# Gathers of 32 slots by four tokens, with the slot on the partition, in the expert stage of a one-core transformer block

### What does this kernel compute?

```python
def peer_ffn(h, wq, sub_keys, u_tab, v_tab):
    def block(xb):                                   # 128 tokens
        q = (xb @ wq).reshape(128, 8, 2, 128)
        s = jnp.einsum('thpd,hpnd->thpn', q, sub_keys)
        s1, i1 = lax.top_k(s[:, :, 0], 16)
        s2, i2 = lax.top_k(s[:, :, 1], 16)
        ...                                          # top 16 of the 16 x 16 sums -> eid, top_s
        g = jax.nn.softmax(top_s, axis=-1)
        a = jax.nn.gelu(jnp.einsum('td,thkd->thk', xb, u_tab[eid]))
        return jnp.einsum('thk,thkd->td', g * a, v_tab[eid])
    return lax.map(block, h.reshape(4, 128, 1024)).reshape(1, 512, 1024)
# x = x + g2 * peer_ffn(h2, ...)
```

### What does the change do?

A gather now takes 32 slots of each of four tokens: partition 32q + i holds slot 32g + i of token 32q + m. The expert numbers and gates of a tile are turned for this in 32 by 32 blocks by VectorE once all four quarters are there. The h2 row that each partition needs is made once for four steps, by TensorE with selectors (a column of the identity, broadcast) in four 32-row groups into one bank, two halves, each copied by ScalarE. The V product has a stationary operand of 128 by 32, nonzero in the columns of the four tokens, and writes 256 channels for each of four column groups; 32 steps make a region of 32 tokens, and x is added from a second half of the same bank. The whole front of the first tile is run before the first step. The sub-keys come transposed from the host and are loaded once for each tile into a buffer shared with the attention's.

```diff
# GpSimd, each gather
-                if t % (2 * PK) == 0:
-                    pool.wait_ge(experts_ready, t // (2 * PK) + 1)
+                if r == 0:
+                    pool.wait_ge(experts_ready, j + 1)
...
+                at = 32 * (r % 4) + token_of(r // 4)
                 pool.indirect_dma_start(
                     uvbuf[t % NB], None, peer_uv[0],
-                    bass.IndirectOffsetOnAxis(ap=eid[:, j % 2, r:r + 1], axis=0),
+                    bass.IndirectOffsetOnAxis(ap=eidT[:, j % 2, at:at + 1], axis=0),
                 ).then_inc(uv_landed[t % NB], 16)
...
# TensorE
+            def make_row(n, half):
+                if 2 * n + half >= 1:
+                    pe.wait_ge(h_copied, 2 * n + half)
...
+                for q in range(4):
+                    rows = slice(32 * q, 32 * q + 32)
+                    at = 32 * q + token_of(m)
+                    last = mm(H[rows, :], ident[rows, at:at + 1].broadcast_to([32, 32]),
+                              front[rows, 1 + j % 2, half * 512:(half + 1) * 512], start=True, stop=True)
+                last.then_inc(h_made, 1)
...
             for s in range(NT * SLOTS):
-                    if r == 0 and j >= 1:
-                        pe.wait_ge(fin_ready, j)
-                    pe.wait_ge(diag_ready, m + 1)
-                    pe.wait_ge(uv_landed[m % NB], 16 * (m // NB + 1))
-                    for half in range(2):
-                        last = mm(acc[half][:, :], diag[:, m % 2, :], vbuf[m % NB][:, half * 512:(half + 1) * 512],
-                                  start=(r == 0), stop=(r == SLOTS - 1))
+                n, g = divmod(s, 4)
+                k = s // 32
+                if g < 2 and n + 1 < 32 * NT:
+                    make_row(n + 1, g)
+                if s % 32 == 0 and k >= 2:
+                    pe.wait_ge(fin_ready, k - 1)
+                pe.wait_ge(lhs_ready, s + 1)
+                pe.wait_ge(uv_landed[s % NB], 16 * (s // NB + 1))
+                for c4 in range(4):
+                    last = mm(acc[k % 2][32 * c4:32 * c4 + 32, 0:256], lhs[:, g % 2, n % 8, :],
+                              vbuf[s % NB][:, 256 * c4:256 * c4 + 256], start=(s % 32 == 0), stop=(s % 32 == 31))
+                last.then_inc(v_used, 1)
+                if s % 32 == 31:
...                                        # x of the region's 32 tokens into acc[k % 2][:, 256:512]
# ScalarE, each step
                 fn(gel[:, at:at + 1], dots[:, at:at + 1], ACT.Gelu).then_inc(gelu_done, 1)
-                fn(wts[:, at:at + 1], gel[:, at:at + 1], ACT.Copy, scale=gates[:, j % 2, r:r + 1]).then_inc(wts_ready, 1)
-                fn(diag[:, s % 2, :], ident, ACT.Copy, scale=wts[:, at:at + 1]).then_inc(diag_ready, 1)
+                fn(lhs[:, g % 2, r8, r8:32:8], gmask[:, 32 * g + token_of(n % 32), :], ACT.Copy,
+                   scale=gel[:, at:at + 1]).then_inc(lhs_ready, 1)
+                if g < 2 and n + 1 < 32 * NT:
+                    copy_row(n + 1, g)              # hrow[:, n % 2, half] <- H, 128 x 512
# VectorE, each step: the dot product with in1=hrow[:, n % 2, :] in place of front[:, 1 + j % 2, :]
# order of the pieces
-            for i in range(SPLIT):
+            for i in range(PIECES):
                 front_piece(0, i)
...
-                if j == 1 and n < SPLIT:
-                    s_at = 58 + (SLOTS - 8 - 58) * sum(WEIGHT[:n]) // sum(WEIGHT[:SPLIT])
-                else:
-                    s_at = SLOTS * j - 8 + SLOTS * (sum(WEIGHT[:n]) - sum(WEIGHT[:SPLIT])) // sum(WEIGHT)
+                s_at = SLOTS * (j - 1) + 1 + (SLOTS - 12) * sum(WEIGHT[:n]) // sum(WEIGHT)
```

More of the change, by code:

```diff
@@ L71, in constants @@
     out[:, C_HK + 8:C_HK + 16] = 1.0
+    out[:, C_QUAD:C_QUAD + 4] = p // 32 == np.arange(4)[None, :]
     for g, w in enumerate(WIN):
@@ L105, in hymba_block @@
         widx = sb("widx", [P, NT, 8])
-        skT = sb("skT", [P, 16, P])
+        shared = sb("shared", [P, 16, P])
+        skT = shared
+        flat = shared[:, :, :].rearrange("p b n -> p (b n)")
         tile_in = sb("tile_in", [P, 3, SEQ])
         front = sb("front", [P, 4, D])
-        gate2 = sb("gate2", [P, D])
+        gate2 = sb("gate2", [P, 256])
+        hrow = sb("hrow", [P, 2, D])
+        lhs = sb("lhs", [P, 2, 8, 32])
+        gmask = sb("gmask", [P, SLOTS, 4])
+        fin = sb("fin", [P, 2, 256])
         odd_x = sb("odd_x", [P, D])
         cst = sb("cst", [P, NCST])
-        bias = sb("bias", [P, 512])
-        score = sb("score", [P, 512])
+        score = flat[:, 1024:1536]
+        bias = flat[:, 1536:2048]
         lg = sb("lg", [P, 2, 512])
-        pr = sb("pr", [P, 2, 512])
+        pr = flat[:, 0:1024].rearrange("p (a n) -> p a n", a=2)
         prT = sb("prT", [P, 2, 512])
@@ L127, in hymba_block @@
         csel = sb("csel", [P, 2, 32])
-        eid = sb("eid", [P, 2, SLOTS], U32)
-        gates = sb("gates", [P, 2, SLOTS])
+        eid = sb("eid", [P, SLOTS], U32)
+        eidT = sb("eidT", [P, 2, SLOTS], U32)
+        gates = sb("gates", [P, SLOTS])
+        gatesT = sb("gatesT", [P, SLOTS])
         dots = sb("dots", [P, DB])
         gel = sb("gel", [P, DB])
-        wts = sb("wts", [P, DB])
-        diag = sb("diag", [P, 2, P])
         A = [bank("A0"), bank("A1")]
         T = [bank("T0"), bank("T1")]
-        B = [bank("B0"), bank("B1")]
+        B = bank("B")
+        H = bank("H")
         acc = [bank("acc0"), bank("acc1")]
@@ L143, in hymba_block @@
         attT = prT[:, 1, :]
+        wk = prT[:, 1, :]
         hT = ring[:, 4:8, :].rearrange("p a n -> p (a n)").rearrange("p (k t) -> p k t", k=KT)
@@ L194, in hymba_block @@
         xt_loaded = [sem(f"xt_loaded{b}") for b in range(2)]
-        out_saved = sem("out_saved")
+        out_saved = [sem(f"out_saved{b}") for b in range(2)]
         kidx_twice = sem("kidx_twice")
@@ L262, in hymba_block @@
         gelu_done = sem("gelu_done")
-        wts_ready = sem("wts_ready")
-        diag_ready = sem("diag_ready")
+        lhs_ready = sem("lhs_ready")
+        h_made = sem("h_made")
+        h_copied = sem("h_copied")
+        gmask_ready = sem("gmask_ready")
+        lhs_zero = sem("lhs_zero")
+        region_done = sem("region_done")
         fin_ready = sem("fin_ready")
@@ L355, in keys_of, with token_of @@
             return (j + 1) * P
+        def token_of(i):
+            return 4 * (i % 8) + i // 8
         behind = {}
-        late_at = (6, 12, 18, 24, 28, 32, 36, 40, 44, 48, 52, 56)
-        for n in range(SPLIT, PIECES):
-            behind[late_at[n - SPLIT]] = [(0, n)]
         for j in range(1, NT):
             for n in range(PIECES):
-                if j == 1 and n < SPLIT:
-                    s_at = 58 + (SLOTS - 8 - 58) * sum(WEIGHT[:n]) // sum(WEIGHT[:SPLIT])
-                else:
-                    s_at = SLOTS * j - 8 + SLOTS * (sum(WEIGHT[:n]) - sum(WEIGHT[:SPLIT])) // sum(WEIGHT)
+                s_at = SLOTS * (j - 1) + 1 + (SLOTS - 12) * sum(WEIGHT[:n]) // sum(WEIGHT)
                 behind.setdefault(s_at, []).append((j, n))
@@ L409, in _ @@
             for half in range(2):
-                for row, at in ((gate1[half], 2 * D), (gate2[:, half * 512:(half + 1) * 512], 5 * D)):
-                    sp.dma_start(row, ada_b[0:1, at + 512 * half:at + 512 * half + 512].broadcast_to([P, 512])).then_inc(gate_bias_in, 16)
+                sp.dma_start(gate1[half], ada_b[0:1, 2 * D + 512 * half:2 * D + 512 * half + 512].broadcast_to([P, 512])).then_inc(
+                    gate_bias_in, 16)
+            for c4 in range(4):
+                sp.dma_start(gate2[32 * c4:32 * c4 + 32, :],
+                             ada_b[0:1, 5 * D + 256 * c4:5 * D + 256 * c4 + 256].broadcast_to([32, 256])).then_inc(gate_bias_in, 16)
             for n in range(5, 8):
@@ L451, in _ @@
             sp.wait_ge(modcol_ready, 12)
+            sp.wait_ge(wout_gated, 2)
             load_wq(3)
@@ L462, in _ @@
             for j in range(NT):
[L463 to L466, removed]
+                for R in range(4):
+                    k = 4 * j + R
+                    sp.wait_ge(fin_ready, k + 1)
+                    for c4 in range(4):
+                        sp.dma_start(out[0, j * P + R:(j + 1) * P:4, 256 * c4:256 * c4 + 256], fin[32 * c4:32 * c4 + 32, k % 2, :]).then_inc(out_saved[k % 2], 16)
+                    if R == 2 and j + 2 < NT:
+                        load_queries(j + 2)
                 if j + 2 < NT:
                     load_x(j + 2)
-            sp.wait_ge(out_saved, 16 * NT)
+            for b in range(2):
+                sp.wait_ge(out_saved[b], 16 * 4 * 2 * NT)
         @block.gpsimd
@@ L696, in front_piece @@
                     if b == 0 and 1 <= g <= 4:
+                        if g == 1:
+                            pe.wait_ge(sk_in, 16 * (j + 1))
                         n = 4 * j + g - 1
@@ L735, in _ @@
                     qi_block(b)
-            for s in range(NT * SLOTS):
[L737 to L741, removed]
-                    if r == 0 and j >= 1:
```

(121 more changed lines are left out.)

59 lines of the change are left out of this document (24 added, 35 removed).

### What does the profiler show before the change?

How to read it: one execution, slowest core, us unless ns; L and a number is a source line. 1 busy time by engine, 2 the same in 40 slices (tenths; PEclk the granted TensorE clock), 3 DMA queues, 4 the chain that set the end, 5 groups by cost and what they waited for, 6 DMA issues and landing times.

```text
span 1825.1 us, 16047 instructions
## 1 busy us (share of the span) xinstructions
PE 1464.7 (80%) x4357; PEld 697.8 (38%) x4357; DVE 1152.0 (63%) x2868; ACT 660.4 (36%) x1851; POOL 607.3 (33%) x530
## 2 busy tenths in 40 slices
PE   3985886788777898888888988778988887777776
PEld 2452455443223454422343544222434543222222
DVE  6578834376674568768555588686545888444444
ACT  3111021233338233343833343336633333333332
POOL 0044301233332332334334323333344333434332
PEclk8997888999899998999999999999999998999999
DMA  9753344888897897999999998999899988999997
GB/s 342 268 200 127 135 154 174 325 349 345 338 366 300 311 355 297 351 360 417 360 338 380 384 341 317 352 361 394 339 350 399 343 331 341 384 411 408 416 417 322
DMA packets 105984, 602.44 MB, mean 330 GB/s; under 512 B 10264, under 2 KB 12392, under 8 KB 40360
## 3 DMA queue, kind: packets, MB, share of 16 engines
q0 software_dynamic: 73728, 536.90, 75.2%
q1 hardware_dynamic: 29416, 61.63, 9.3%
q10 hardware_dynamic: 2752, 2.88, 0.4%
HBM read 596.27 MB, written 4.98 MB: 329 GB/s over the span
## 4 chain that ended last, share of the span: by engine, by line
PE 36%; DMA 28%; DVE 17%; ACT 10%; issue 7%; POOL 1%; SPq 0%; DVEq 0%; ACTq 0%
DMA ring<-in_peer_uv,eid 26%; PE acc L747 21%; PE A L569 5%; DVE ring L1237 4%; PE B L714 3%; PE A L676 3%; DVE wq_sb L981 2%; ACT diag L915 2%; ACT L909 2%; ACT wts L911 2%; ACT L849 1%; ACT gel L909 1%; POOL ring L505 1%; DMA wq_sb<-in_peer_wq 1%; PE acc L728 1%
## 5 line engine op out<-in xcount | busy, mean ns | idle before, releaser
L747 PE MATMUL acc<-ring,diag 128*128 128x512 f32 x2048 | 1021.1, 635 | 265.0 <-ACT diag L915 258.7
L1237 DVE SCALAR_TENSOR_TENSOR ring<-ring,front 128x1024 f32<-128x1024 f32 x512 | 620.7, 1223 | 460.5 <-DMA ring<-in_peer_uv,eid 458.7
L505 POOL DMA_INDIRECT ring<-in_peer_uv,eid x512 | 543.8, 1062 | 1057.2 <-PE acc L747 953.0
L747 PEld LDWEIGHTS acc<-ring,diag 128*128 128x128 f32 x2048 | 377.7, 198 | 831.2 <-ACT diag L915 479.1
L909 ACT ACTIVATE gel<-dots 128x1 f32<-128x1 f32 x512 | 102.9, 201 | 672.6 <-DVE ring L1237 671.6
L915 ACT ACTIVATE diag<-cst,wts 128x128 f32<-128x128 f32 x512 | 205.5, 401 | 110.7 <-PE acc L747 95.6
L911 ACT ACTIVATE wts<-gel,gates 128x1 f32<-128x1 f32 x512 | 150.8, 295 | 16.6
L714 PEld LDWEIGHTS B<-front,wq_sb 128*128 128x128 f32 x1024 | 123.9, 194 | 38.0 <-issue 21.5
L714 PE MATMUL B<-front,wq_sb 128*128 128x128 f32 x1024 | 125.3, 277 | 16.3 <-DMA wq_sb<-in_peer_wq 16.3
L569 PE MATMUL A<-ring 128*128 128x512 f32 x128 | 57.9, 609 | 1.2 <-DVE ring L1001 1.2
L569 PE MATMUL A<-front,ring 128*128 128x512 f32 x128 | 58.6, 612 | 0.0
(11 more groups left out here) (177 smaller groups left out, 1027.0 us busy)
## 6 DMA issues: line engine op xcount, KB each, us to landing
wq_sb<-in_ada_w SPq DMA_DIRECT2D x8, 2048.0 KB, 11.0
wq_sb<-in_peer_wq SPq DMA_DIRECT2D x4, 2048.0 KB, 14.7
ring<-in_peer_uv,eid POOLq DMA_INDIRECT x512, 7.9
ring<-in_ada_w SPq DMA_DIRECT2D x2, 2048.0 KB, 13.0
front<-in_ada_w SPq DMA_DIRECT2D x2, 2048.0 KB, 14.1
ring<-in_w_in SPq DMA_DIRECT2D x2, 2048.0 KB, 8.5
front<-in_w_in SPq DMA_DIRECT2D x2, 2048.0 KB, 10.0
wout_sb<-in_w_out SPq DMA_DIRECT2D x1, 4096.0 KB, 24.1
```

Of the source, the lines that this page charges most:

```text
L505: pool.indirect_dma_start(uvbuf[t % NB], None, peer_uv[0], bass.IndirectOffsetOnAxis(ap=eid[:, j % 2, r:r + 1], axis=0),).then_inc(uv_land ...
L747: last = mm(acc[half][:, :], diag[:, m % 2, :], vbuf[m % NB][:, half * 512:(half + 1) * 512], start=(r == 0), stop=(r == SLOTS - 1))
L1237: v.scalar_tensor_tensor(out=buf, in0=buf, scalar=1.0, in1=front[:, 1 + j % 2, :], op0=ALU.mult, op1=ALU.mult, accum_out=dots[:, s % DB:s ...
```

### What were the times without the change?

| | |
|---|---|
| median of the runs | 1827.86 us |
| profiled execution, its own time | 1826.9 us |
| its span | 1825.1 us |
| PE busy | 1464.7 us (80%), 4357 matmul instructions |
| VectorE busy | 1152.0 us (63%) |
| ScalarE busy | 660.4 us (36%) |
| GpSimd busy | 607.3 us (33%) |
| gather queue, share of the 16 DMA engines | 75.2%, 536.90 MB |
| granted TensorE clock, mean | 0.945 of full speed |
| chain that ended last | PE 36%, DMA 28%, VectorE 17%, ScalarE 10% |

### What was predicted before the run?

The prediction took the gather stage as the bound, set by transfers, with PE nearly as tight beside front work. It summed 1828 + 48 (start) + 60 (TensorE) - 35 (accumulator hand-offs) = 1900 us, range 1680 to 2000.

### Did it help?

The kernel now needs 2.6% less time.

The kernel takes 1780.22 us (median of four runs, 1775.69 to 1786.67) against 1826.72 us (median of four, the three of before and one more): 0.974 of the time, 95% interval 0.969 to 0.978. The profiled execution took 1786.67 us, its span is 1784.9 us. I had forecast 1900 us.

What follows compares the result with a forecast made beforehand.

Steps and rivals of the forecast that it cites:

- five units in place of eight, 1.25 us: V product of a step: only the second pass of one column group overlaps the first of the next, 1.25 us.
- +60 us: Steps with front work: TensorE at 2.5 us a step, not 2.0, costs 4 to 6% of 1200 us, 50 to 70.
- the sign: Whole kernel: predicted slower, 1900 us from 1828; chances slower 0.52, faster 0.36, within 1% 0.12.
- PE would want 211 of 200 us between 1300 and 1500 us: Stretch with front work: 68 steps become 170 us of PE, the other 41 us stay, more than it has.
- the start: Before the first gather: all four expert groups must be finished, three more than before, about 45 to 50 us later.
- the floor: Gather steps: no fewer bytes per gather, so the transfers keep 2.49 us as the least a step takes.
- the hand-off of the accumulators: Late accumulator hand-offs vanish and give back 20 to 40 us.
- the rival: Gather steps: all four groups run fully at once, PE about 1.1 us, transfers alone set 1670 to 1700 us; faster 0.36.

### Why was the prediction wrong?

**The main cause.** The kernel takes 1780.2 us in place of 1826.7 us because a relief of TensorE and a smoother start of the tiles outweigh a new order of the front pieces that costs time. Measured one after another: the new order alone, on the old data path and with the queries loaded early, takes 1859.1 us against 1828.3 us of the kernel before in the same series (+31 us); with half of the V product left out as well (channels 512 to 1023) it takes 1807.6 us (-51 us); the changed kernel takes 1780.2 us (-27 us). The last difference is put down to the tile start by traces alone, where steps 0 to 8 of tiles 1 to 3 are 27 us shorter in sum; no run shows it by itself. The relief comes from the four column groups running at once: with the V matmuls of the changed kernel put into a single column group (in 30 of 32 steps, so that channels 256 to 1023 are left out of the output) the kernel took 1880.9 us, 101 us more than the changed kernel and 2.8% more than the kernel before.

**Wrong: only neighbouring passes of two column groups overlap, "five units in place of eight, 1.25 us".** I had priced a step at 2.5 us of TensorE, 1.25 us for the V product and half of 2.5 us for the h2 rows, against 2.0 us before, and so put TensorE into the sum with +60 us. This was the step that turned the sign: with the -51 us that half of the V product was worth in place of the +60 us, the sum 1828 + 48 - 51 - 35 gives 1790 us. At the full clock the eight V passes took 0.64 us, and 1.91 us when put into one group. The eight passes of an h2 row half took 1.06 us, not 2.5 us. So a step costs 0.64 + 1.06/2 = 1.2 us of TensorE at the full clock. I had reasoned that both passes of an fp32 matmul stand one behind the other in the queue and so keep the next group waiting. The records show four passes starting within 21 ns and the other four 0.24 us later, again within 21 ns; they don't name the group of a pass, and I take the two sets for the first and the second passes. The Trainium skill, TensorE: Matmul & The Clock Gate, section "The mechanism" (under "What overlaps and what doesn't"), from which I had started, says that starts and ends never leave the program's order, and the recorded starts and ends do rise in that way here; that the passes of a group must hold up the next was my own inference. The section "Measured speedup vs the span model" of the same page has 3.07 times for four row groups; here four column groups gave 1.91 / 0.64 = 3.0 times.

**Wrong with it: PE would want 211 of 200 us between 1300 and 1500 us.** It was busy 134.6 us, for 73 gathers in place of 68. The tiles with front work, for which the +60 us stood, took 79 us less, 57 us of it in tile 0, most of which is the order's doing (below).

**Right in kind, too small: the start.** I put the wait for three more quarters of the expert numbers at 45 to 50 us, about 15 us each of VectorE; the first gather came 59 us later. The second quarter's numbers came 23.5 us after the first's, since PE did the last query projections ahead of its scores, and the third's 19.8 us after that, with PE waiting 8.1 us for a load of query weights. Only the fourth's came 14.9 us later, as priced.

**Right: the floor.** I had kept 2.49 us a step, set by the transfers, as the least that a step can take. The last tile, which has no front work beside it, ran at 319.4 us / 127 steps = 2.51 us a step, DMA share 1.01, in the changed kernel, and at 2.52 us with the V passes in one group.

**Right in size, without a reason given: the hand-off of the accumulators,** 20 to 40 us in the sum. Steps 0 to 8 of tiles 1 to 3 took 3.56, 3.75 and 3.39 us each before and 2.69, 2.71 and 2.54 us after, 22 us in all, with some relief of TensorE in it; against the old data path in the new order with half of the V product it is 27 us. Both are read from traces.

**Wrong in the rival: 1670 to 1700 us if all groups ran at once.** They did, and the time was 1780 us, since I let every step run at 2.55 us once TensorE was free (and 512 x 2.55 + 350 is 1656 us, not 1670 to 1700). Steps with front work took 2.85 us on average, and there is a second limit beside TensorE. In the attention stretch each step waits for a chain through PE, VectorE and ScalarE with two function-table loads of 1.28 us in it; with Exp in place of Gelu, which does away with the loads (74 in the changed kernel, one in that run) and leaves gelu out, the kernel took 1741.3 us, 39 us less. What then remains above the floor, about 95 us (1051.1 us for 384 steps against 384 x 2.49 = 956 us), lies mostly with the output projection (25 us, steps 45 to 67) and the expert scores (60 us, steps 68 to 127), where VectorE is busy up to 0.95; that VectorE is what holds them wasn't tried.

**Where the gain of the tiles went:** tile 0 gained 57 us. Of this, 43 us came by the new order alone (375.1 us in place of 418.6 us on the old data path), for which the sum had no term. 15 of the 43 us lie in steps 0 to 8, which took 5.06 us each before and 3.18 us in that run: before, TensorE did the tile's own last query products for the expert scores among these steps and waited there for a load of their weights, with the ring of buffers behind it. The line of the page before:

```profile
L714 PE MATMUL B<-front,wq_sb 128*128 128x128 f32 x1024 | 125.3, 277 | 16.3 <-DMA wq_sb<-in_peer_wq 16.3
```

In the new order these products stand ahead of the first step. The start, 59 us later, took back more than tile 0 gained. Tiles 1 and 2 gained only 8 and 14 us: the relief of TensorE and the smoother tile start were met by the new order, which on the old data path made these two tiles 13 and 6 us slower, about 6 us of each in steps 0 to 8. Whether the rest in tile 1 comes from the tighter spread of the front (116 steps in place of 128) isn't shown. Tile 3 gained 19 us, 7 us of it by the order alone.

### What carries over to other kernels?

Where small matmuls can be put into different 32-column groups, as here, expect them to run at once (1.91 us became 0.64 us), and if no row shows it, let one measurement of four groups against one decide before the sum is made; the sign of this forecast hung on it. Freeing an engine that is busy 89% of a stretch gives back only a part of what is freed: 195 us less of PE's busy time gave 51 us, and 399 us more cost 101 us, about a quarter each time. When the stages with side work run above the floor, look for the stretch where a link of the chain is busy with something that does no work, such as a function table going back and forth.

### What did the runs show of the hardware?

- Eight fp32 passes of 128 x 256 into four column groups: 0.64 us at full granted clock, 1.08 us at half, 1.91 us into one group at full clock. Eight passes of 32 x 512 in four row and column groups: 1.06 us and 1.93 us.
- With TensorE relieved its granted clock fell: 0.945 before, 0.818 after (0.70 between 1600 and 1700 us, PE busy 66%), 0.964 with V in one group. The same h2-row matmuls were busy 357.1 us at the mean clock of 0.818 and 275.6 us at 0.964. The last tile took the same time at either clock, 319.4 and 320.4 us, since the transfers held it.
- A gather of 128 rows of 8 KB kept its pace in both layouts, one row for each of 128 tokens or 32 for each of four: 2.49 us a step at 411 GB/s late in the last tile before, and 2.51 us on average over the last tile at 421 GB/s after.
- A function-table load on ScalarE took 1.28 us, and the changes between the tables of Gelu and Exp cost this kernel 39 us.
